# Moving VectorE work behind the gate step, and the operands of two normal products behind the last Winograd unit

## The edit

Four pieces of work change their place; none is added or removed. In the first chunk of both feed-forward stages two of the four `build_full` tiles of B21 and B22 and the weight split of the last `gate_step` move behind that step, and the `lo` parts of B11 and U1 move ahead of the first `add_out`. At the end of the first feed-forward stage the page sums move ahead of the first `add_out`, and `input_lo` moves ahead of `split_lo`. In the last mix unit, the high and low part of B12 move behind that unit's last copies.

```diff
@@ mix_products_scalar @@
                 if not last:
                     block_hi_last(unit_n + 1, z + 1)
-                else:
-                    act.wait_ge(z_product, 6 * z + 3)
-                    nc.scalar.activation(b_hi(MIX, B12), b_12[:, :, :], ACT.Copy).then_inc(x0_hi, 1)
@@ scalar, after the mix units @@
             first_tile_half(MIX_FIRST + MIX_ZN - 1, mix_rows(MIX_ZN - 1))
+            nc.scalar.activation(b_hi(MIX, B12), b_12[:, :, :], ACT.Copy).then_inc(x0_hi, 1)
             split_hi(P_MIX_OUT - 1, 1, KD)
@@ vector, gate_step @@
-            def gate_step(pair, j, q, f, tile, next_kt, stage=None):
+            def gate_step(pair, j, q, f, tile, next_kt, stage=None, late_split=False):
...
-                split_lo(pair + 1, j, next_kt)
+                if not late_split:
+                    split_lo(pair + 1, j, next_kt)
...
                 nc.vector.tensor_tensor(lo, g_f[:, :, :], hi.bitcast(F32), ALU.subtract).then_inc(g_ready, 1)
+                if late_split:
+                    split_lo(pair + 1, j, next_kt)
@@ vector, ffn, first chunk @@
-                        build_full(s, norm, range(KB, KD))
-                        gate_step(p0 + 1, 1, q0 + 3, f, 3, kt)
+                        build_full(s, norm, range(KB, KB + 2))
+                        gate_step(p0 + 1, 1, q0 + 3, f, 3, kt, late_split=True)
+                        build_full(s, norm, range(KB + 2, KD))
                         build_sum(s, U1, b_full(s, B11), b_12[:, :, :], ALU.subtract)
                         build_sum(s, T3, b_full(s, B22), b_12[:, :, :], ALU.subtract)
                         build_sum(s, T2, b_full(s, U1), b_full(s, B22), ALU.add)
                         dve.wait_ge(mm_done, 2 * (p0 + pairs))
                         build_sum(s, T4, b_full(s, T2), b_full(s, B21), ALU.subtract)
+                        build_lo(s, TURN_ORDER[:2])
...
+                    if f == 0 and c == LAST_CHUNK:
+                        page_sums_vector(dve)
                     if c < LAST_CHUNK:
                         add_out(p0, 0, 0, 0.5, False)
                         split_lo(p0 + 1, 0, kt)
                         if c == 0:
-                            build_lo(s, TURN_ORDER[:3])
+                            build_lo(s, TURN_ORDER[2:3])
@@ vector, ffn, last chunk @@
                             add_out(p0 + i, j, i, 0.5, True, KD * stage + 4 * i + 2 * j)
-                            if not (last and f == 1):
-                                split_lo(p0 + i + 1, j, KD if last else kt)
                             if f == 0:
                                 for t in range(2):
                                     input_lo(stage + 1, 4 * i + 2 * j + t)
-                                if i == j == 0:
-                                    page_sums_vector(dve)
+                            if not (last and f == 1):
+                                split_lo(p0 + i + 1, j, KD if last else kt)
@@ mix_products_vector @@
-                if last:
-                    dve.wait_ge(x0_hi, B_FROM[MIX] + NW + 1)
-                    nc.vector.tensor_tensor(b_lo(MIX, B12), b_12[:, :, :], b_hi(MIX, B12).bitcast(F32), ALU.subtract)\
-                        .then_inc(x0_lo, 1)
-                else:
+                if not last:
                     block_lo_four(nxt, z + 1)
@@ vector, after the mix units @@
             mix_drained(MIX_Z + MIX_ZN - 1)
+            dve.wait_ge(x0_hi, B_FROM[MIX] + NW + 1)
+            nc.vector.tensor_tensor(b_lo(MIX, B12), b_12[:, :, :], b_hi(MIX, B12).bitcast(F32), ALU.subtract)\
+                .then_inc(x0_lo, 1)
             split_lo(P_MIX_OUT - 1, 1, KD)
```

## What the kernel has to compute

```python
def swiglu(h, w_in, w_out):
    a, b = jnp.split(h @ w_in, 2, axis=-1)
    return (jax.nn.silu(a) * b) @ w_out

x = x + 0.5 * swiglu(rmsnorm(x, norm_ffn1[l]), ffn1_w_in[l], ffn1_w_out[l])
m, k, v, lf, s_fin = token_mix(rmsnorm(x, norm_mix[l]), w_in_mix[l], ...)   # starts with h @ w_in
x = x + m
x = x + 0.5 * swiglu(rmsnorm(x, norm_ffn2[l]), ffn2_w_in[l], ffn2_w_out[l])
```

## The kernel as it stood

| what | value |
|---|---|
| median of 3 runs | 1241.37 us (1240.31 to 1243.67) |
| the profiled execution | 1243.67 us, span 1241.8 us |
| TensorE matmul busy | 1203.9 us (97%) |
| VectorE busy | 883.7 us (71%) |
| ScalarE busy | 589.7 us (47%) |
| chain that ended last, by engine | PE 76%, DVE 11%, issue 4%, ACT 4% |
| mean granted clock of TensorE | 0.992 |

### Its profile

One profiled execution on the slowest core, in us unless ns is written; L12 is line 12 of the kernel. 1 busy time (PEld: TensorE's weight loads), 2 busy tenths in 40 slices (PEclk: granted clock), 3 DMA queues, 4 the chain that ended last, 5 costly groups with the idle time before them and its releaser, 6 DMA issues.

```text
span 1241.8 us, 29874 instructions
## 1 busy us (share of the span) xinstructions
PE 1203.9 (97%) x11909; PEld 1119.4 (90%) x11909; DVE 883.7 (71%) x1661; ACT 589.7 (47%) x1103; POOL 102.2 (8%) x247
## 2 busy tenths in 40 slices
PE   9999999999999999998989999999999999999998
PEld 8999999999999999995656566599989999999998
DVE  6799838847968898737665566654789838847944
ACT  6444424524534344527767676633354424524534
POOL 1000000000013000001312522223000000000000
PEclk9999999999999999999989899999999999999999
DMA  8133332333335354358898989623133333323322
GB/s 210 36 101 102 103 102 84 92 99 102 94 109 181 90 127 104 101 204 276 285 371 310 337 314 342 203 69 103 52 85 102 111 94 94 91 90 101 94 77 73
DMA packets 195633, 177.38 MB, mean 143 GB/s; under 512 B 11921, under 2 KB 157874, under 8 KB 195250
## 3 DMA queue, kind: packets, MB, share of 16 engines
q1 hardware_dynamic: 194338, 171.93, 44.1%
q0 software_dynamic: 1104, 3.67, 0.8%
q10 hardware_dynamic: 64, 0.02, 0.0%
HBM read 164.42 MB, written 11.16 MB: 141 GB/s over the span
## 4 chain that ended last, share of the span: by engine, by line
PE 76%; DVE 11%; issue 4%; ACT 4%; SPq 3%; DMA 2%; ACTq 0%; DVEq 0%
PE ps L2388 33%; PE ps L2250 28%; PE ps L1060 2%; PE ps L2479 2%; PE ps L1145 2%; PE ps L1160 2%; SPq L665 2%; DMA d_keys<-in_cache_k 1%; PE ps L985 1%; DVE b_lo L2914 1%; DVE z_lo L2945 1%; DVE b_full L2908 1%; PE ps L1025 1%; PE ps L1005 1%; SPq L680 1%
## 5 line engine op out<-in xcount | busy, mean ns | idle before, releaser
L2388 PE MATMUL ps<-b_lo,z_hi 128*128 128x272 f32 x1232 | 356.8, 290 | 0.0
L2388 PE MATMUL ps<-b_hi,z_hi 128*128 128x272 f32 x1008 | 290.8, 288 | 2.4 <-ACT z_kept L2619 1.5
L2388 PE MATMUL ps<-b_hi,z_lo 128*128 128x272 f32 x1008 | 290.7, 288 | 0.0
L2388 PEld LDWEIGHTS ps<-b_lo,z_hi 128*128 128x128 f32 x1232 | 231.5, 188 | 0.0
L2388 PEld LDWEIGHTS ps<-b_hi,z_hi 128*128 128x128 f32 x1008 | 190.0, 189 | 3.0 <-issue 1.9
L2388 PEld LDWEIGHTS ps<-b_hi,z_lo 128*128 128x128 f32 x1008 | 189.7, 188 | 0.0
L2250 PE MATMUL ps<-g_hi,w_hi 128*128 128x272 f32 x704 | 148.8, 290 | 4.3 <-DVE w_lo L2840 3.7
L2250 PE MATMUL ps<-g_lo,w_hi 128*128 128x272 f32 x704 | 148.0, 289 | 0.0
L2250 PE MATMUL ps<-g_hi,w_lo 128*128 128x272 f32 x704 | 147.4, 288 | 0.0
L2544 ACT ACTIVATE w_hi<-w_raw 128x1536 fp32r<-128x1536 f32 (+2 forms) x48 | 74.6, 1555 | 146.0 <-PE ps L2250 146.0
L3022 DVE SCALAR_TENSOR_TENSOR xT<-ps,xT 128x544 f32<-128x544 f32 x70 | 47.4, 720 | 98.5 <-PE ps L2250 98.5
(11 more groups left out here) (442 smaller groups left out, 2452.2 us busy)
## 6 DMA issues: line engine op xcount, KB each, us to landing
w_raw<-in_ffn_w_in SPq DMA_DIRECT2D x87, 512.0 KB, 4.9
d_keys<-in_cache_k SPq DMA_DIRECT2D x128, 256.0 KB, 5.7
d_values<-in_cache_v SPq DMA_DIRECT2D x124, 256.0 KB, 5.9
w_raw<-in_ffn_w_out SPq DMA_DIRECT2D x48, 384.0 KB, 3.6
w_raw<-in_w_in_mix SPq DMA_DIRECT2D x28, 512.0 KB, 4.8
w_raw<-in_ffn_w_out SPq DMA_DIRECT2D x16, 256.0 KB, 2.8
w_raw<-in_w_out_mix SPq DMA_DIRECT2D x8, 512.0 KB, 5.0
x_scratch<-xT SPq DMA_DIRECT2D x1, 2176.0 KB, 7.6
```

The lines of the kernel that those rows point to most:

```text
L2388: mm = pe.matmul(bank(out), w[j][:, a, k * P:(k + 1) * P], x, start=(k == 0 and n_pass == 0 and not more), stop=(k == KB - 1 and n_pass == ...
```

## Forecast, written ahead of the run

TensorE bounds nearly everywhere; where the change acts, it waits for operands VectorE and ScalarE make just in time. 2.4 + 1.5 + 2.8 + 1.5 = 8.2 us on 1241.4 gave 1249.5 us, range 1245.0 to 1254.0.

## Measured

New time over old: 1.0117, so slower.

The changed kernel takes 1255.66 us (median of 4 runs, 1253.76 to 1256.89) against 1240.84 us for the kernel before in the same comparison (1238.14 to 1243.67): ratio 1.0117, 95% interval 1.0092 to 1.0144. It is slower, as forecast, but by 14.8 us and not by 8.2, and lies above the stated range. The profiled executions span 1255.5 and 1241.8 us; TensorE's matmul busy time is nearly the same (1205.3 against 1203.9 us), but two things hide in that. Outside the attention part of the mix stage the changed kernel's matmuls are 6.1 us longer busy (970.7 against 964.6 us), at the lower clock, and 10.4 us more are waits. Inside it, where the code is the same, the kernel before happened to take 2.8 us longer (260.7 against 257.9 us). Together that is the 13.7 us between the spans.

What follows compares the result with a forecast made beforehand.

Steps and rivals of the forecast that it cites:

- First chunk, first stage: First feed-forward stage, first chunk: TensorE's wait for `w_lo` grows by about 2.4 us, the weight split ending near 81.7.
- First chunk, second stage: Second feed-forward stage, first chunk: the `w_lo` wait grows about 2.4 us, 0.6 to 1.5 come back; counted as 1.5 us.
- Mix stage: Ahead of the plain mix units: TensorE has nothing to do for about 2.8 us until B12's low part is made.
- Page sums and the order of `input_lo`: End of the first feed-forward stage: the page sums and `input_lo` have slack; no term in the sum.
- Clock: Behind the longer TensorE waits: one more drop of the granted clock, about 1.5 us on average.

## Looking back

### Why the prediction was right in direction and too small in size

**The main cause.** Work of VectorE was put ahead of weight splits and operands for which TensorE was about to wait, or already did. TensorE now stands still at four places for 5.1, 3.7, 3.0 and 5.0 us, where it had two waits of 2.0 and 1.7 us for the same operands, and the granted clock halves for a while behind all four, where it did so behind one. Between marks in the two traces the first stage's first chunk costs 2.5 us more, the stretch with the page sums 5.5, the mix projection 4.7 and the second stage's first chunk 3.8: 16.5 us. The attention part, whose code is the same, took 2.8 us less in this pair of profiles by chance, which leaves 13.7; the timed medians differ by 14.8. Undoing the moves of the two first chunks gave back 6.2 us by the medians (1249.47 against 1255.66 us), putting the page sums back 4.2 (1251.50), and putting B12 back 2.4 (1253.27). Taken as ratios to the kernel before, which was timed beside each, these are 5.2, 2.7 and 0.4 us. So the timed runs tell the first apart from noise, the others hardly, and neither sum reaches 14.8; the places and their sizes rest on the marks.

**First chunk, first stage: right.** The forecast took half of four norm products and one weight split as delayed, about 1 us of it as given back by an earlier gate step, two low parts ahead of the split, and so 2.4 us. T4 came at 77.0 us (76.8 forecast), the split ended at 81.8 (81.7 forecast, though the rows it was added from give 81.9), and the stretch grew by 2.5 us. The wait itself grew more, by 3.2 us, since TensorE reached it 0.7 us earlier. Its clock cost nothing new: the 96 matmuls behind the wait took 13.65 us, and 13.63 before. With the low parts alone put back the wait went from 5.1 to 4.1 us, so two thirds of the added wait come from the norm products and the late split, which were not tried apart. Most of that is a delay of T4, of ScalarE's copy of T4, and behind it in ScalarE's order of the high part of the very weights that TensorE needs.

**First chunk, second stage: wait right, clock too small.** Forecast were 1.5 us, plus an unplaced share for the clock; measured were 3.8. The wait grew from 1.72 to 4.95 us, and the unit behind it started 2.8 us later, where 2.4 were forecast. What was missing is the clock. The 96 matmuls behind the wait took 14.80 us (12.26 before), the first 48 of them 8.97 us at a mean granted clock of 0.66:

```profile
929.69 8.97 PE ps L2250 x48
```

That is 2.5 us. Before, and with the first chunk put back, the clock was 1.00 there. Of this, 1.4 us were hidden again, since TensorE no longer waited 0.84 us for a block's low part, as forecast, and waited 0.47 instead of 1.06 us for a bank copy.

**Mix stage: right on the wait.** The forecast counted a bank copy, 1.11 us of ScalarE and 1.28 of VectorE, 2.8 us in all; the wait was 2.96 us. The clock then averaged 0.87 and the two plain units took 25.8 us instead of 24.0, so the stretch up to their end grew by 4.7 us. With B12 alone put back it was the old one again (90.83 us; 90.84 before, 95.57 changed).

**Page sums and the order of `input_lo`: wrong, and the largest miss.** The forecast said in one sentence that both had slack. It gave no row for that and did not count what the page sums wait for: a gather that may be issued only after the last `g_lo`. Before, this gather had landed by the time VectorE had drained a unit, split weights and made the first low parts of the mix stage's input, and nothing waited for it. Moved ahead of those, the page sums make VectorE stand 7.14 us with nothing to do, and 4.8 us of sums, the drain, `input_lo` and the split follow in series. Moved alone in the kernel before they cost 3.6 us by the medians (1.0 to 4.8) and 1.15 us in the profile, with a wait of 0.60 us. With the page sums put back and `input_lo` still ahead of the split there was no wait. Both with the gather landing at the same time gave 2.08 us, and with a gather landing later 3.72 us and a fall of the clock. The two moves compete for the same slack, and the first chunk's moves seem to take from it too: the gather took 7.3 to 7.8 us from issue to landing in the four kernels with two low parts ahead of the weight split there, and 6.0 to 6.3 us in the four without. Why it did is open. The size of 5.5 us is that of one pair of profiles; three kernels with the same code up to that point lost 3.7, 5.5 and 7.0 us, with waits of 3.2 to 3.7 us and no fall of the clock in the cheapest.

**Clock: one fall expected, three came.** The forecast put 1.5 us on it as an average. New falls cost 1.5 us behind the page sums (31.8 us for units that take 30.3), 1.8 us in the mix stage and 2.5 us in the second stage, 5.8 us in all. The fall that was there before, behind the first wait, was priced at some 2 us. It made the matmuls behind it 1.4 us longer (13.63 us for 96 of them, 12.27 at full clock with the first chunk put back), and hardly any of that was lost: at full clock TensorE reached the next mark only 0.2 us earlier, as it then waited 0.57 us for a block's low part and 1.05 instead of 0.47 us for a bank copy. With the mix wait filled by matmuls of constants the clock stayed at 1.00 under a DMA share of 0.99; left empty, it averaged 0.87 at a share of 1.03. The Trainium skill, "TensorE: Matmul & The Clock Gate", section "What's actually happening", says that the throttled state is the default and that activity lifts it; by that rule, the traces of the mix stage agree: the fall follows the idle stretch and not the DMA load.

The sum, step by step:

| step | forecast, us | measured between marks, us | of it clock |
|---|---|---|---|
| first chunk, first stage | 2.4 | 2.5 | 0.0 |
| page sums and `input_lo` | 0 | 5.5 | 1.5 |
| mix stage | 2.8 | 4.7 | 1.8 |
| first chunk, second stage | 1.5 | 3.8 | 2.5, 1.4 of it hidden |
| clock, one more fall | 1.5 | in the rows above | |
| attention part, same code | 0 | −2.8 | chance |
| sum | 8.2 | 13.7 | |

The step that failed is the slack of the page sums and `input_lo`, put at nothing and measured at 5.5 us; next comes the clock, one fall for 1.5 us where three came.

### What to carry to other kernels

Before moving an instruction earlier on an in-order engine, look at what it waits for: a wait that was hidden behind other work becomes that engine's idle time, and everything behind it in its order is late, on other engines too. Filling an idle gap of VectorE is worth nothing if the gap was the price of being ready the moment the bottleneck's operand could be made; put the operand of the bottleneck first and the fill behind it. Moves that draw on the same slack have to be tried together as well as alone, and a new wait of TensorE should be priced with the chance of a lower clock behind it, here mostly 1.5 to 3.0 us on top of waits of 3 to 5 us, less what later waits take up of it.

### What the runs showed of the hardware

- The clock behind a short wait is not sure. Behind waits of 4.1 to 5.2 us it fell all ten times, in five profiles, and behind the wait of 2.96 us ahead of the plain mix units in all four. Behind waits of 1.7 to 1.8 us in the second stage it stayed full in all three. Between them one and the same place went both ways: in the first stage a fall behind 1.97 us in the kernel before (0.78) and behind 1.88 us with the page sums moved alone, and 1.00 behind 1.99 us with the first chunk put back; at the page sums a fall behind 3.72, 3.51 and 1.84 us, none behind 3.24 and 2.08.
- VectorE's times change with what GpSimd does beside it. In the changed kernel a weight split of 128x1536 took 2.91 us when it started 0.25 us behind GpSimd's additions of squares. One that started 0.3 us ahead of such an addition took 1.75 us, and the addition took 2.66 us, against 4.38 us for two in the first case. So in these rows being beside GpSimd is not enough; the longer split is the one that started second:

```profile
379.32 1.75 DVE L2838 TENSOR_TENSOR w_lo<-w_raw,w_hi 128x1536 fp32r<-128x1536 f32 x1
...
379.63 2.66 POOL L3327 TENSOR_TENSOR sumsq<-sumsq,x_sq 128x544 f32<-128x544 f32 x1 [14.09 <-ACT x_sq L2730]
...
384.02 2.91 DVE L2838 TENSOR_TENSOR w_lo<-w_raw,w_hi 128x1536 fp32r<-128x1536 f32 x1
...
383.77 4.38 POOL L3327 TENSOR_TENSOR sumsq<-sumsq,x_sq 128x544 f32<-128x544 f32 x2 [1.48 <-ACT x_sq L2730]
```

Before, with the other order, the split took 1.76 us there and `input_lo`, beside GpSimd's additions, 3.68 instead of 1.48, so the loss had only changed its victim. GpSimd's times are rough in a profile. The Trainium skill, "SBUF — State Buffer", section "Who interferes with whom", says that a `tensor_tensor` of VectorE with both inputs in SBUF contends with GpSimd's reads; the rows of the weight split agree.
- The same gather took 6.3, 6.2, 6.2 and 6.0 us from issue to landing in the kernel before and the three kernels with the page sums moved alone, the first chunk put back and the low parts put back, and 7.8, 7.7, 7.3 and 7.6 us in the changed kernel and the other three. So the landing that a place waits for can move by over 1 us with a change elsewhere; what moves it is not shown.
